# 32-column stationary tiles for expert items of at most 32 tokens, in a decoder layer with a mixture of experts

## What was changed

The routing now also makes a table that says for each item whether it has at most 32 tokens. For such an item gate/up uses eight outputs of 32 tokens x 256 columns, at PSUM partitions 0, 32, 64 and 96 of two banks, and 32-column stationary tiles; the activations then lie in four partition blocks of 32. Down uses 32-column tiles too: even and odd blocks of the contraction are summed apart, in partitions 32 apart, and the combine adds the two, since the gate matrix names each token in both halves (`iotas`, 0 to 31 twice). Other items are computed as before, in the other branch.

```diff
+TAB_S: one more part of the table
             def item(i, t):
                 e = pe.value_load(tab[...])
-                return e, pe.value_load(odd_tab[...])
+                few = pe.value_load(tab[0:1, bass.ds(2 * i + (t + TAB_S), 1)], min_val=0, max_val=1)
+                return e, few, pe.value_load(odd_tab[...])
 ...
-                for q in range(4):
-                    last = mm(PS[q // 2][64 * (q % 2):64 * (q % 2) + 64, :], one_row,
-                              bias[:, 512 * q:512 * q + 512], True, False)
+                wide_out = [PS[q // 2][64 * (q % 2):64 * (q % 2) + 64, :] for q in range(4)]
+                few_out = [PS[q // 4][32 * (q % 4):32 * (q % 4) + 32, 0:256] for q in range(8)]
+                def half(small):
+                    outs_, width, m = (few_out, 256, HALF) if small else (wide_out, 512, SLOTS)
+                    for q, out in enumerate(outs_):
+                        last = mm(out, one_row[:, 0:m], bias[:, width * q:width * q + width], True, False)
 ...
-                    for q in range(4):
-                        at = parts[part] + 2048 * (k % 4) + 512 * q
-                        last = mm(PS[q // 2][64 * (q % 2):64 * (q % 2) + 64, :], xs[k], sb[:, at:at + 512], False, k == KD - 1)
+                        for q, out in enumerate(outs_):
+                            at = parts[part] + 2048 * (k % 4) + width * q
+                            last = mm(out, xg[:, k, 64 * t:64 * t + m], sb[:, at:at + width], False, k == KD - 1)
 ...
+                with pe.If(few < 1):
+                    half(False)
+                with pe.If(few > 0):
+                    half(True)
 ...                                  # down
+                            p = 64 * (t ^ hf)
+                            if small:
+                                p += 32 * (k % 2)
+                                at = 128 * (k % 2) + 32 * (k // 2)
+                                last = mm(PS[2 + hf][p:p + 32, :], hT[:, at:at + 32], dn_w[:, k, 512 * hf:512 * hf + 512],
+                                          k < 2, k >= KD - 2)
 ...
+                with pe.If(few < 1):
+                    rows(False)
+                with pe.If(few > 0):
+                    rows(True)
 ...                                  # VectorE, routing
-            tt(tmpP[:], before[:], P[:], ALU.mult).then_inc(S("routed"), 1)
+            tt(tmpP[:], before[:], P[:], ALU.mult)
+            dve.drain()
+            ts(before[:], before[:], counts[0:NE, 0:1], BIG + HALF, ALU.add, ALU.is_le)
+            dve.drain()
+            tt(before[:], before[:], P[:], ALU.mult).then_inc(S("routed"), 1)
 ...                                  # VectorE, select_gates
+                few = [dve.value_load(tab[0:1, bass.ds(2 * i + (t + TAB_S), 1)], min_val=0, max_val=1) for t in range(2)]
+                rows = [iotas[:, bass.ds(SLOTS * few[t], SLOTS)] for t in range(2)]
-                        dve.tensor_scalar(selg[:, c, 64 * k:64 * k + 64], iota, pos[k % 2], gat[k % 2], ALU.is_equal, ALU.mult)
+                        dve.tensor_scalar(selg[:, c, 64 * k:64 * k + 64], rows[k % 2], pos[k % 2], gat[k % 2], ALU.is_equal, ALU.mult)
```

More of the change, by code:

```diff
@@ L50 @@
 EXTRA_AT = NE // 2
-TAB_ST, TAB_E, TAB_W = 1, 64, 128
+TAB_ST, TAB_E, TAB_S, TAB_W = 1, 64, 128, 192
 MAX_ITER = (NE + OVER) // 2
@@ L62 @@
 C_W = 834 + 64
+HALF = SLOTS // 2
 R_GU, R_DN = 0, 16384
@@ L215, in decoder_layer @@
         one_row = cst[:, C_ONE0:C_ONE0 + 64]
+        iotas = own("iotas", [128, 2 * SLOTS])
         cw = own("cw", [128, 32 * CC])
@@ L247, in decoder_layer @@
         st6 = own("st6", [128, 6])
+        counts = own("counts", [128, 1])
         mv = own("mv", [128, NC, 2])
@@ L918, in item, with gate_up @@
                 e = pe.value_load(tab[0:1, bass.ds(2 * i + (t + TAB_E), 1)], min_val=0, max_val=NE - 1)
-                return e, pe.value_load(odd_tab[0:1, bass.ds(e, 1)], min_val=0, max_val=1)
-            def gate_up(i, t, e, odd):
+                few = pe.value_load(tab[0:1, bass.ds(2 * i + (t + TAB_S), 1)], min_val=0, max_val=1)
+                return e, few, pe.value_load(odd_tab[0:1, bass.ds(e, 1)], min_val=0, max_val=1)
+            def gate_up(i, t, e, few, odd):
                 n = 2 * i + t
@@ L928, in gate_up @@
                     pe.wait_ge(S("y_add"), 6 * i + 5)
-                xs = [xg[:, k, 64 * t:64 * t + 64] for k in range(KD)]
-                for q in range(4):
-                    last = mm(PS[q // 2][64 * (q % 2):64 * (q % 2) + 64, :], one_row,
-                              bias[:, 512 * q:512 * q + 512], True, False)
[L933 to L941, removed]
-                    for q in range(4):
-                        at = parts[part] + 2048 * (k % 4) + 512 * q
-                        last = mm(PS[q // 2][64 * (q % 2):64 * (q % 2) + 64, :], xs[k], sb[:, at:at + 512], False, k == KD - 1)
[L945 to L956, removed]
+                wide_out = [PS[q // 2][64 * (q % 2):64 * (q % 2) + 64, :] for q in range(4)]
[4 more added lines that the diff above has]
+                        last = mm(out, one_row[:, 0:m], bias[:, width * q:width * q + width], True, False)
+                    last.then_inc(S("bias_used"), 1)
+                    def rows(k, part):
+                        if k % 2 == 0 and part == 0:
+                            pe.wait_ge(S(f"gu_in{k // 2}"), 8 * e + 16)
+                        elif k % 2 == 0 and part == 3:
+                            pe.wait_ge(S(f"gu_odd{k // 2}"), 8 * e + 8)
+                        elif k % 2 == 0:
+                            pe.wait_ge(S(f"gu_in{k // 2}"), 16 * e + 16)
+                        for q, out in enumerate(outs_):
+                            at = parts[part] + 2048 * (k % 4) + width * q
+                            last = mm(out, xg[:, k, 64 * t:64 * t + m], sb[:, at:at + width], False, k == KD - 1)
+                        if k == KD - 1:
+                            last.then_inc(S("gu_done"), 1)
+                        elif k % 2 == 1:
+                            last.then_inc(S(f"gu_used{k // 2}"), 1)
+                    with pe.If(odd < 1):
+                        for k in range(4):
+                            rows(k, 0)
+                    with pe.If(odd > 0):
+                        for k in range(4):
+                            rows(k, 3)
+                    for k in range(4, KD):
+                        rows(k, 1)
@@ L971, in combine, with down @@
                             .then_inc(S("combined"), 1)
-            def down(i, t, e):
+            def down(i, t, e, few):
                 n = 2 * i + t
@@ L978, in down, with rows @@
                 last.then_inc(S("h_tr"), 1)
[L979 to L991, removed]
+                def rows(small):
+                    for k in range(KD):
+                        if k in (0, 2):
+                            pe.wait_ge(S("h_ev"), 2 * n + 1 + k // 2)
+                        if k % 4 == 0:
+                            pe.wait_ge(S(f"dn_in{k // 4}"), 16 * e + 16)
+                        for hf in range(2):
+                            p = 64 * (t ^ hf)
[4 more added lines that the diff above has]
+                                          k < 2, k >= KD - 2)
+                            else:
+                                at = 128 * (k % 4) + 64 * (k // 4)
+                                last = mm(PS[2 + hf][p:p + 64, :], hT[:, at:at + 64], dn_w[:, k, 512 * hf:512 * hf + 512],
+                                          k == 0, k == KD - 1)
+                        if k == 3:
+                            last.then_inc(S("dn_used0"), 1)
+                    last.then_inc(S("dn_done"), 1)
+                with pe.If(few < 1):
+                    rows(False)
+                with pe.If(few > 0):
+                    rows(True)
             gsb_, usb_, sgb_, hsb, hT = gsb
@@ L1005, in _ @@
             with pe.Fori(0, n_iter) as i:
-                e0, odd0 = item(i, 0)
-                gate_up(i, 0, e0, odd0)
+                e0, few0, odd0 = item(i, 0)
+                gate_up(i, 0, e0, few0, odd0)
                 combine(i)
-                down(i, 0, e0)
-                e1, odd1 = item(i, 1)
-                gate_up(i, 1, e1, odd1)
+                down(i, 0, e0, few0)
+                e1, few1, odd1 = item(i, 1)
+                gate_up(i, 1, e1, few1, odd1)
                 pe.wait_ge(S("selg"), i + 1)
@@ L1021, in _ @@
                 pe.wait_ge(S("selT"), i + 2)
-                down(i, 1, e1)
+                down(i, 1, e1, few1)
             pe.wait_ge(S("xg"), n_iter + 1)
@@ L1289, in _ @@
             dve.tensor_copy(gc[:], PS[7][:, 128:159]).then_inc(S("gains"), 1)
+            dve.tensor_copy(iotas[:, 0:SLOTS], iota)
+            for at in (SLOTS, SLOTS + HALF):
+                dve.tensor_copy(iotas[:, at:at + HALF], iota[:, 0:HALF])
             dve.wait_ge(S("root"), 1)
@@ L1687, in _ @@
             ts(extra[:], cnt, float(SLOTS), None, ALU.is_gt)
```

(5 more changed lines are left out.)

## What the kernel has to compute

```python
logits = (xt @ w_router) + b_router                  # xt: (320, 1024)
top_logit, top_expert = lax.top_k(logits, 4)
gates = jax.nn.softmax(top_logit, axis=-1)
# for each expert e, the tokens that chose it:
gu = xb @ w_gate_up[e] + b_gate_up[e]                # (n, 2048)
gate = jnp.minimum(gu[:, :1024], 7.0)
up = jnp.clip(gu[:, 1024:], -7.0, 7.0)
h = (up + 1.0) * gate * jax.nn.sigmoid(1.702 * gate)
y = h @ w_down[e] + b_down[e]
# each token: sum over its 4 experts of gate * y
```

## Where the time went without the edit

| what | value |
|---|---|
| median of 3 runs | 1574.03 us (1572.88 to 1575.78) |
| profiled execution, its span | 1572.3 us |
| TensorE matmul busy | 1472.2 us (94% of the span) |
| TensorE weight load busy | 700.9 us (45%) |
| VectorE, ScalarE busy | 486.5 us (31%), 240.9 us (15%) |
| memory read, mean rate | 429.51 MB, 275 GB/s |
| chain that ended last | TensorE 87%, VectorE 4%, DMA 3%, ScalarE 2% |
| scaled sigmoid of an item (line 1249) | 36 times, from 523.0 to 1545.9 us |
| longest waits of TensorE after 400 us | for ScalarE's copies 18.3 us in 37 waits; for a weight transfer none listed |

### Its profile

How to read it: one execution, slowest core, us unless ns; L and a number is a source line. 1 busy time by engine, 2 the same in 40 slices (tenths; PEclk the granted TensorE clock), 3 DMA queues, 4 the chain that set the end, 5 groups by cost and what they waited for, 6 DMA issues and landing times.

```text
span 1572.3 us, 19991 instructions
## 1 busy us (share of the span) xinstructions
PE 1472.2 (94%) x6981; PEld 700.9 (45%) x6982; DVE 486.5 (31%) x1078; ACT 240.9 (15%) x545; POOL 64.6 (4%) x74
## 2 busy tenths in 40 slices
PE   5996899997897999999999999999999999999997
PEld 2664556564444344344344344434434434434433
DVE  1246665664325131131121221221221221221212
ACT  1122333332410011011001101101101110110100
POOL 2003110101110000000000000000000000000000
PEclk9998999999997999999999999999999999999999
DMA  8014111210432799999789999999997899997642
GB/s 294 20 40 142 31 31 38 52 30 14 186 138 78 307 421 417 420 421 418 297 321 410 420 420 418 419 421 419 418 390 321 337 420 416 422 422 279 266 160 87
DMA packets 98136, 431.75 MB, mean 275 GB/s; under 512 B 19066, under 2 KB 27573, under 8 KB 65300
## 3 DMA queue, kind: packets, MB, share of 16 engines
q1 hardware_dynamic: 96798, 429.61, 68.2%
q0 software_dynamic: 688, 1.20, 0.3%
q10 hardware_dynamic: 622, 0.59, 0.1%
HBM read 429.51 MB, written 2.23 MB: 275 GB/s over the span
## 4 chain that ended last, share of the span: by engine, by line
PE 87%; DVE 4%; DMA 3%; ACT 2%; DVEq 2%; issue 1%; SPq 1%; ACTq 1%
PE bank L508 83%; PE bank L511 4%; DMA arena<-in_b_gate_up_dram 1%; ACT arena L1043 1%; DVE arena L1281 1%; DMA arena<-in_w_in_dram 1%; DVE m L1281 1%; DMA arena<-in_conv_w_dram 1%; DVE m L1485 0%; DVEq L1550 0%; SPq L327 0%; DVE arena L1284 0%; DVEq L1419 0%; DVEq L1484 0%; DVE s L1522 0%
## 5 line engine op out<-in xcount | busy, mean ns | idle before, releaser
L508 PE MATMUL bank<-arena 128*64 128x512 f32 (+8 forms) x5768 | 1305.1, 513 | 31.2 <-ACT arena L1043 20.8
L508 PEld LDWEIGHTS bank<-arena 128*64 128x64 f32 (+2 forms) x5768 | 580.2, 158 | 714.5 <-issue 640.1
L1284 DVE TENSOR_SCALAR arena<-bank 128x512 f32<-128x512 f32 (+1 forms) x74 | 47.0, 676 | 776.3 <-PE bank L508 776.3
L1043 ACT ACTIVATE arena<-bank 128x256 f32<-128x256 f32 (+3 forms) x264 | 121.5, 486 | 486.8 <-PE bank L508 259.1
L511 PE MATMUL bank<-cst,arena 128*128 128x128 f32 (+5 forms) x663 | 102.8, 286 | 40.3 <-DVE arena L1469 12.2
L511 PEld LDWEIGHTS bank<-cst,arena 128*128 128x128 f32 (+5 forms) x663 | 78.1, 146 | 78.3 <-issue 45.6
L1249 ACT ACTIVATE arena<-arena 128x512 f32<-128x512 f32 x36 | 22.7, 629 | 571.5 <-DVE arena L1284 571.5
L1281 DVE TENSOR_TENSOR arena<-arena,bank 128x512 f32<-128x512 f32 (+1 forms) x135 | 83.7, 678 | 23.8 <-PE bank L508 23.6
L508 PE MATMUL bank<-arena,cst 128*64 128x512 f32 (+4 forms) x308 | 74.6, 590 | 5.3 <-issue 3.6
L1522 DVE TENSOR_REDUCE s<-arena 128x8 f32<-128x512 f32 x64 | 43.9, 686 | 78.4 <-ACT arena L1174 76.2
L1515 DVE SCALAR_TENSOR_TENSOR arena<-arena,cw 128x256 f32<-128x256 f32 x128 | 55.8, 476 | 0.1
(11 more groups left out here) (169 smaller groups left out, 277.8 us busy)
## 6 DMA issues: line engine op xcount, KB each, us to landing
arena<-in_w_gate_up_dram SPq DMA_DIRECT2D x128, 2048.0 KB, 16.0
arena<-in_w_down_dram SPq DMA_DIRECT2D x64, 2048.0 KB, 12.2
arena<-in_cache_kv_latent_dram SPq DMA_DIRECT2D x64, 128.0 KB, 2.0
arena<-in_w_in_dram SPq DMA_DIRECT2D x2, 2048.0 KB, 19.4
arena<-in_w_out_dram SPq DMA_DIRECT2D x1, 4096.0 KB, 12.8
arena<-in_w_in_dram SPq DMA_DIRECT2D x2, 1344.0 KB, 11.1
arena<-in_w_uq_dram SPq DMA_DIRECT2D x1, 1152.0 KB, 7.9
arena<-in_x_prompt_dram SPq DMA_DIRECT2D x1, 1024.0 KB, 7.1
```

The lines of the kernel that those rows point to most:

```text
L508: return pe.matmul(out, lhsT, rhs, start=a, stop=b)
L1043: return act.activation(out, in_, ACT.Copy)
L1284: return dve.tensor_scalar(out, a, s1, s2, op0, op1) if s2 is not None else dve.tensor_scalar(out, a, s1, None, op0)
```

## A guess before measuring

TensorE bounds the loop now, weight transfers next: 1440 us without gaps, 32 us of gaps at second items and a tail of about 32 us give 1504; routing and branches add 2, so 1506 profiled, 1508 median, range 1485 to 1545.

## Timing with the edit

Run time went up by 4.6%.

| | before | after |
|---|---|---|
| median | 1574.27 us (4 runs, 1572.88 to 1575.78) | 1645.59 us (4 runs, 1645.21 to 1651.70) |
| profiled execution, its span | 1572.3 us | 1643.4 us |
| TensorE matmul busy | 1472.2 us | 1343.4 us |
| instruction packets of queue 8 | 14 | 171 |
| mean granted clock of TensorE | 0.984 | 0.921 |

The ratio is 1.0463, with a 95% interval of 1.0451 to 1.0476: the change makes the kernel slower by 71 us, although TensorE is busy with matmuls for 129 us less. Lines of the page after: busy time, DMA queues (packets, MB, share of 16 engines), and the chain that ended last.

What follows compares the result with a forecast made beforehand.

Steps and rivals of the forecast that it cites:

- TensorE bounds the expert loop, 58.4 us for an iteration: Expert loop before the change: TensorE busy 59.06 of 60 us, one iteration of two items taking 58.4 us.
- A small item saves about 11 us, if four tiles stream side by side: Gate/up (13.9 us) and down (7.1 us): an item of at most 32 tokens needs half of both.
- The doubt: Gate/up's doubled weight loads, 110 ns each: without overlap 128 take 14.1 us, only down halves, about 1545 us.
- The weight transfers are the next bound, and the time follows them: Expert loop: a pair's weights take 60 us at 419 GB/s; 31 experts take 930 us, 1440 us without a gap.
- The estimate of 1504 us: Whole kernel: last transfer near 1535 us plus a tail of about 32 us, less the shortening forecast, gave 1504.
- 32 us of gaps in the transfers at second items: Weight queue at four experts' second items: gaps of about 8 us each, 32 in all, an estimate.
- With longer routing and branches 2 us more: Routing and branches: their added length costs 2 us, giving 1506 us in a profile and 1508 in the median.
- The strongest way to a slower kernel: Expert items: four tiles don't overlap, doubled loads and branches add 1 us an item, about 1600 us; slower: chance 0.05.

## Looking back

### Why the prediction was wrong

The forecast was 1508 us, faster than 1574; measured were 1645.59 us, slower by 4.6%. The main cause is that the second branch makes TensorE's loop body too long to stay in its instruction store, so that its code is fetched again in every iteration. The instruction queue carried 171 packets instead of 14, nine of them in one iteration, and TensorE stood idle for 200 us in gaps of up to 10.4 us. Behind these gaps its granted clock was lower, so that its matmuls became shorter by only 129 us. With the same long code but every item sent through the old branch, so that TensorE did exactly the old matmuls, the kernel took 1725 us (one run) against 1574: code that never runs costs 150 us there, 108 us of gaps and 43 us of longer matmul time.

Point by point:

- **TensorE bounds the expert loop, 58.4 us for an iteration.** Right: busy for 59.06 of 60 us, and without a single wait for weights.
- **A small item saves about 11 us, if four tiles stream side by side.** Right at full clock. Where no gap came before it, gate/up took 7.09 us instead of 13.9, down 3.64 instead of 7.09, and the bias rows 1.07 instead of 1.89: 11.1 us. The doubt was that twice as many weight loads of about 110 ns each would take 14.1 us in gate/up. They lasted 123 ns in the mean, but overlapped: the gate/up with 128 of them took 7.09 us.
- **The weight transfers are the next bound, and the time follows them.** Right as a mechanism. With every item sent through 32-column tiles and the wide code left out, so that an item's tokens beyond 32 are not computed, the kernel took 1479.5 us at 419 GB/s, with 222 us of waits for transfers on TensorE. The estimate of 1504 us for the time that follows the transfers was too high for that kernel: it had 32 us of gaps in the transfers at second items, and around 800 us there was none (420 GB/s). That kernel has 36 small items and the change only 18, so what the change would take with its code kept was not measured.
- **"With longer routing and branches 2 us more."** This is the step that failed. The branches were priced as a few instructions. Their price is what they do to the length of the loop body, about 1850 instructions instead of 800, and that was 200 us of idle time. The sum also has no term for the clock. The 18 small items should have made the matmuls 18 x 11.1 = 200 us shorter; they became 129 us shorter, so the lower clock cost about 71 us (an estimate from these figures). 200 us saved, against 200 us idle and 71 us of clock, leave the kernel 71 us slower. The strongest way to a slower kernel that I named was tiles that don't overlap plus 1 us of branches an item, about 1600 us; neither half of it is what happened, and the real loss was greater.

That it is the long body, and not the tiles or a jump as such, is shown by shorter versions. With 32-column tiles in down alone, a body of about 970 instructions, there were 15 instruction packets and 1 us of such gaps, and the kernel took 1552.0 us, a ratio of 0.987 (0.985 to 0.989). With gate/up added for the second item of each iteration, about 1410 instructions, there were 16 packets, 3 us of gaps, and 1531.5 us, a ratio of 0.973 (0.972 to 0.975). That kernel computes the same as the whole change and leaves out only the small branch of gate/up for the first item. Adding it, some 440 instructions, turned 1531.5 into 1645.6 us. The shorter bodies also have fewer branches; a body made longer without branches was not tried, so the limit may depend on more than the count of instructions.

The evidence was in the profile before, in the line of the instruction queue:

```profile
q8 instruction: 14, 0.23, 0.1%
```

These are 14 packets in all, none of them after 560 us, for a loop that runs 18 times and to about 1546 us. So the loop was read once and kept. The question whether a body twice as long would be kept too was there to be asked, and the diff more than doubles it.

The Trainium skill, "Runtime: NRT & Kernel Launch", section "Instruction fetch mechanics", says that the store is refilled in blocks of 16 KiB (256 instructions), and that a taken branch to a block outside the current window of two such blocks forces a fetch before execution can go on. The trace agrees with the block, 2.80 MB / 171 = 16.4 KB a packet, and with the stall, whose longest part stands at the jump to the loop's head. It does not agree with the window: a body of about 1410 instructions, well over two blocks, was kept for all iterations. The same section gives TensorE's store 128 KiB, 2048 instructions, by which a body of about 1850 would be kept; here it was not, and the measurement decides.

Part of the idle time comes from what else is being moved. With a quarter of the weights moved, and the code and the matmuls unchanged, the gaps fell from 200 to 115 us, the one ahead of the same iteration from 10.3 to 5.9 us, with the same 171 packets. The profile counts the instruction packets among the work of the 16 DMA engines, which the weights keep full. That a packet waits there, and not at the memory behind them, is the likely reading and was not shown.

The rest of the loss is the clock. In 634.2 to 636 us, right behind the gap of 10.4 us, the granted clock was 0.50, the lower of its two levels (1.2 GHz), and the bias rows of an iteration that begins after a gap took up to 3.68 us instead of 1.9. The kernel before had no idle time of more than 1.3 us in its loop, and its clock was 1.00 from 520 to 1540 us. The slower gate/up comes from the clock and not from the transfers beside it. Behind a gap it took 8.8 us at a clock of 0.80, both with the transfers at 422 GB/s and, with a quarter of the weights moved, at 129 GB/s; with every item small and the wide code left out, 96 of its 128 matmuls took 5.37 us at a clock of 1.00 beside 425 GB/s, which is the rate of 7.09 us for all.

### What to carry to other kernels

A second version of a hot path in a loop is not free because it is not taken: count the instructions of the engine's loop body before and after, and look at the line of the instruction queue, whose packets should not grow with the number of iterations. Here a body of about 1410 instructions on TensorE was kept and one of about 1850 was not, so the best use of special cases was to put them where they save most per instruction (down: some 170 instructions for 22 us) and to stop before the limit. Where an engine is idle and the profile names no releaser, place the gaps against the jumps of the program and against the packets of the instruction queue before looking for data. And price a gap at more than its length: here 200 us of gaps came with about 71 us of longer matmul time at a lower clock.

### What the runs showed of the hardware

- A loop body of about 1850 TensorE instructions was fetched again in each iteration: 9 packets of 16.4 KB in 634.24 to 692.84 us, three of them in the gap at the loop's head. With bodies of about 800 and 1410 instructions the queue carried no packet after 560 us, with 970 and 1235 one.
- Ahead of the same iteration, bringing the code back at the head of the loop took 5.9 us with the DMA engines a third busy and 10.3 us with them full, although the code fetched again is only 2.6 MB beside 430 MB of weights.
- Four 32-column tiles side by side gave twice the rate of two 64-column ones for float32 matmuls at a granted clock of 1.00: 3.64 against 7.09 us in down (512 columns), 7.09 against 13.9 us in gate/up (256 columns against 512).
- After TensorE had stood idle for 10.4 us its granted clock was 0.50 for the next matmuls (634.2 to 636 us), and gate/up behind such gaps took 8.7 to 8.8 us instead of 7.09.
